# Moving the q/k normalisation of the next head pair ahead of a step's softmax work on VectorE

## The edit

In the loop over the steps on VectorE, the two `normed_qk` calls of the next head pair move from behind `g_normed(g + 1)` and `g_biased(g + 2)` to ahead of them. This concerns steps 4, 12 and 20. The lists of the other engines, the waits, buffers and instructions stay the same.

```diff
             for g in range(GSTEPS):
                 i, t = g // 8, g % 8
                 more = i + 1 < H // 2
+                if t == 4 and more:
+                    normed_qk(i + 1, 0)
+                    normed_qk(i + 1, 1)
                 if g + 1 < GSTEPS:
                     g_normed(g + 1)
                 if g + 2 < GSTEPS:
                     g_biased(g + 2)
-                if t == 4 and more:
-                    normed_qk(i + 1, 0)
-                    normed_qk(i + 1, 1)
                 if t == 0 and 0 < i:
                     pooled_lo(i - 1)
```

## What the kernel has to compute

```python
def forgetting_attention(q, k, v, f_logit, q_g, k_g):
    q = rms_norm(q, q_g)
    k = rms_norm(k, k_g)
    scale = 1.0 / math.sqrt(dh)
    c = jnp.cumsum(jax.nn.log_sigmoid(f_logit), axis=1)
    ...
        s = jnp.einsum("bhqd,bhkd->bhqk", q_blk, k_h) * scale
        s = s + cq_blk[..., :, None] - c_k[:, :, None, :]
        s = jnp.where(mask[None, None], s, -jnp.inf)
        p = jax.nn.softmax(s, axis=-1)
        return jnp.einsum("bhqk,bhkd->bhqd", p.astype(v_h.dtype), v_h)
```

## The kernel as it stood

| | |
|---|---|
| median of 3 | 1921.61 us (1918.61 to 1921.88) |
| profiled execution | 1921.88 us, span 1920.1 us |
| mean granted TensorE clock | 0.963 of full speed |
| busy: TensorE matmul | 1831.0 us, 95% |
| busy: VectorE | 1187.4 us, 62% |
| busy: ScalarE | 912.5 us, 48% |
| chain that ended last | PE 85%, DVE 6%, issue 4%, ACT 3% |
| the 32 steps | about 767 to 915 us of the span |

### Its profile

How to read it: one execution, slowest core, us unless ns; L and a number is a source line. 1 busy time by engine, 2 the same in 40 slices (tenths; PEclk the granted TensorE clock), 3 DMA queues, 4 the chain that set the end, 5 groups by cost and what they waited for, 6 DMA issues and landing times.

```text
span 1920.1 us, 26165 instructions
## 1 busy us (share of the span) xinstructions
PE 1831.0 (95%) x8550; PEld 1424.5 (74%) x8550; DVE 1187.4 (62%) x1834; ACT 912.5 (48%) x1386; POOL 186.6 (10%) x219
## 2 busy tenths in 40 slices
PE   7999889899999959999999999999996999999999
PEld 5777667778888737666688888887773778888887
DVE  6777774589889653445466666224898566666422
ACT  4566641378888643554444444214663544444311
POOL 0000000222232100001000000000774000000000
PEclk8999988599999969999999999999998999999999
DMA  9433141699999552111223233331110223233331
GB/s 401 170 99 99 56 136 51 235 325 382 375 383 379 189 187 66 34 45 34 77 78 108 88 99 98 110 94 59 64 62 28 67 67 108 88 99 98 110 98 55
DMA packets 72786, 259.21 MB, mean 135 GB/s; under 512 B 10256, under 2 KB 10384, under 8 KB 71440
## 3 DMA queue, kind: packets, MB, share of 16 engines
q1 hardware_dynamic: 67536, 247.85, 37.4%
q0 software_dynamic: 4608, 8.40, 1.2%
q10 hardware_dynamic: 576, 2.10, 0.3%
HBM read 254.11 MB, written 12.58 MB: 139 GB/s over the span
## 4 chain that ended last, share of the span: by engine, by line
PE 85%; DVE 6%; issue 4%; ACT 3%; DMA 1%; DVEq 0%; SPq 0%; POOL 0%; ACTq 0%; POOLq 0%
PE ps L959 18%; PE ps L961 18%; PE ps L960 18%; PE ps L1141 3%; PE ps L1142 3%; PE ps L1143 3%; PE ps L936 2%; PE ps L1020 1%; DVE ps L2143 1%; PE ps L1161 1%; PE ps L1162 1%; PE ps L1163 1%; PE ps L1041 1%; PE ps L979 1%; PE ps L1197 1%
## 5 line engine op out<-in xcount | busy, mean ns | idle before, releaser
L959 PE MATMUL ps<-h_hi,w_hi 128*128 128x512 f32 x1184 | 473.9, 400 | 0.7 <-DVE x L1732 0.5
L961 PE MATMUL ps<-h_hi,w_lo 128*128 128x512 f32 x1184 | 461.9, 390 | 0.0
L960 PE MATMUL ps<-h_lo,w_hi 128*128 128x512 f32 x1184 | 461.6, 390 | 0.0
L123 DVE TENSOR_TENSOR w_lo<-raw,w_hi 128x1024 fp32r<-128x1024 f32 x212 | 266.4, 1260 | 195.8 <-ACT w_hi L118 190.5
L118 ACT ACTIVATE w_hi<-raw 128x1024 fp32r<-128x1024 f32 x212 | 221.4, 1049 | 210.2 <-PE ps L961 168.6
L959 PEld LDWEIGHTS ps<-h_hi,w_hi 128*128 128x128 f32 x1184 | 222.5, 188 | 75.8 <-issue 31.6
L961 PEld LDWEIGHTS ps<-h_hi,w_lo 128*128 128x128 f32 x1184 | 222.4, 188 | 47.8
L960 PEld LDWEIGHTS ps<-h_lo,w_hi 128*128 128x128 f32 x1184 | 222.6, 188 | 46.6 <-issue 2.9
L2086 DVE SCALAR_TENSOR_TENSOR tmp<-ps,param,tmp 128x511 f32<-128x511 f32 (+1 forms) x176 | 131.9, 749 | 133.4 <-ACT tmp L847 121.4
L162 DVE TENSOR_TENSOR w_lo<-ring,w_hi 128x1024 fp32r<-128x1024 f32 x128 | 149.8, 1220 | 31.8 <-ACT w_hi L158 31.6
L847 ACT ACTIVATE tmp<-ps,param 128x512 f32<-128x512 f32 x88 | 68.5, 779 | 179.5 <-PE ps L961 179.5
(11 more groups left out here) (306 smaller groups left out, 2818.4 us busy)
## 6 DMA issues: line engine op xcount, KB each, us to landing
ring<-in_w_m SPq DMA_DIRECT2D x192, 512.0 KB, 5.4
raw<-in_w_b SPq DMA_DIRECT2D x180, 512.0 KB, 3.5
raw<-in_w_a SPq DMA_DIRECT2D x32, 512.0 KB, 3.8
ada_late<-in_ada_b SPq DMA_DIRECT2D x32, 512.0 KB, 4.6
ada<-in_ada_a SPq DMA_DIRECT2D x8, 1024.0 KB, 17.0
y_tok<-y_dram SPq DMA_DIRECT2D x8, 512.0 KB, 7.2
x<-in_x SPq DMA_DIRECT2D x2, 1024.0 KB, 5.5
h_dram<-h_tok ACTq DMA_DIRECT2D x4, 512.0 KB, 3.2
```

The costliest lines, as they stand in the source:

```text
L123: dve.tensor_tensor(self.lo[:, s, :], self.raw[:, s, :], self.hi[:, s, :].bitcast(F32), ALU.subtract).then_inc(self.lo_done, 1)
L959: pe.matmul(dst, hi, a_hi, start=first, stop=False, skip_group_check=True)
L960: pe.matmul(dst, hi, a_lo, start=False, stop=False, skip_group_check=True)
L961: return pe.matmul(dst, lo, a_hi, start=False, stop=last, skip_group_check=True)
```

## On the chip

The edit cost 0.92% of the run time.

The changed kernel took 1939.69 us in the median of 6 runs (1930.69 to 1940.71), the kernel before 1919.14 us in its 6 (1916.89 to 1921.88). The ratio is 1.0092, with a 95% interval of 1.0078 to 1.0107: slower by 17.7 us (15.0 to 20.5, the interval times 1919.14). The two medians lie further apart, by 20.6 us: five of the six runs are at 1939.36 us or above, while all 23 executions of the changed kernel on record have a mean of 1937.2 us. The profiled execution has a span of 1938.8 us, 18.7 more than before.

A forecast was written before the change was run, and what follows sets the result against it. The prediction took TensorE as the limit where the change acts, with VectorE having no lead there. Three places at 3.14 us give 9.4 us, so 1921.6 + 9.4 = 1931.0 us, range 1926.5 to 1935.0.

The forecast's parts named there:

- VectorE has no lead, so what holds it back holds back TensorE: In step 4 TensorE's transposes start 0.17 us after running dry, waiting for VectorE, so VectorE's delay passes on.
- The reciprocal starts 3.14 us later, because the two products wait for ScalarE's root factors: In step 4, VectorE's reciprocal moves from 795.22 to about 798.36, behind both products, and the transposes from 795.80 to about 798.94.
- Three places make 9.4 us, and nothing gives it back: At the three moved executions, 3.14 us each add 9.4 us; dense TensorE has hardly any idle time to recover it.
- A gap of three microseconds could lower the clock and add some microseconds: Behind the gaps, the granted clock could fall for a while, adding some microseconds; outside the sum, it bounds the range above.
- TensorE may have slack behind the places: Behind each place, TensorE slack might take up most of the delay, leaving time near 1922 us; within 0.2% had chance 0.09.

## Looking back

### Why the prediction was right about the late start and still too low

The main cause of the measured 17.7 us is a standstill of TensorE at three places, which is paid twice: once as the late start, and once as half clock for the work behind it. Each of the first two costs 6.2 us (44.18 and 44.11 us to the next place, where it had been 37.94 and 37.91), the third 6.8 up to the end of the attention. With other matmuls laid into the standstill, and VectorE and ScalarE left in the new order, a place cost 3.06 us, the clock stayed at 1.00, and the kernel took 1929.4 us instead of 1939.69.

The forecast was 1931.0 us, in a range of 1926.5 to 1935.0: a base of 1921.6 us and three late starts of 3.14 us. The kernel before measured 1919.14 us in the median of its six runs, so the rise was missed by more than the times tell: 9.4 us forecast, 17.7 measured. Its steps, one by one:

- **VectorE has no lead, so what holds it back holds back TensorE.** Right. The transposes had waited 0.17 us for VectorE and now waited 3.25, 3.26 and 3.26 us.
- **The reciprocal starts 3.14 us later, because the two products wait for ScalarE's root factors.** Right: TensorE's next transposes came 3.1 us late. VectorE's wait for ScalarE grew from 0.46 to 1.66 us, with 0.67 us for the first product and about as much for the second behind it. With only the first product moved, the standstill was 2.58 us.
- **Three places make 9.4 us, and nothing gives it back.** Right for this term. With the standstill filled, so that only the late start was left, the kernel took 8.4 us more (5.2 to 11.7), and the attention stage was 163.7 us long (764.7 to 928.4) against 155.0, which is 8.7 us. What is missing from 9.4 was won back behind the third place, where the delay to the end of the stage was 2.6 us.
- **A gap of three microseconds could lower the clock and add some microseconds.** This is the step that failed. It was named as a possibility and left out of the sum, and the upper bound of 1935.0 left 4 us for it. In the profiled execution it happened at every one of the three places and cost 3.2, 3.2 and 4.1 us: the attention stage took 174.2 us, and 163.7 with the standstill filled, so the clock alone took 10.5 us, more than the late starts themselves. Late starts and clock make 8.7 + 10.5 = 19.2 us, which is what the stage grew by. That this could happen was to be seen in the trace of the kernel before: behind a wait of 2.51 us in the first attention, the granted clock was 0.50 in 252 to 256 us, with TensorE busy all the time.
- **TensorE may have slack behind the places.** Wrong but for a fraction, and it was rated unlikely: the filled kernel lost 3.06 and 3.05 us at the first two places, and 2.6 at the third. With the change at the first place only, step 4 to step 12 took 44.14 us and the whole kernel 5.4 us more.

The Trainium skill (TensorE: Matmul & The Clock Gate, "HAM oscillation — how this bites in real kernels") describes this pattern: a wait lets the clock fall and the next batch of matmuls starts at the lower one, again at each wait, and the penalty is half of the throttled time. The trace agrees on the size: behind the first place the clock was 0.50 for 6 us and 0.79 over the next 2, which gives an estimated loss of 6 x 0.5 + 2 x 0.21 = 3.4 us by that rule, near the 44.18 - 41.00 = 3.2 measured from the distances; behind the third, 9 us at 0.50 give an estimated 4.5, against 4.1 measured. It agrees on the order of events only at the third place, where the clock fell within the wait. At the first two the matmuls began again at full clock, and it fell 1.7 and 1.9 us later.

What stays open is why a slow stretch is long or short. Read in windows of half a microsecond, these are the ten places, in the traces of four kernels, at which moved products held TensorE up and the clock fell (the cost is the time to the next place, or from the third to the end of the stage, over that of the kernel before):

| kernel, place | standstill, us | clock fell, seen from the restart of TensorE | slow stretch, us | cost, us |
|---|---|---|---|---|
| changed, first | 3.25 | 1.7 us after | 6.8 | 6.2 |
| changed, second | 3.26 | 1.9 us after | 6.8 | 6.2 |
| changed, third | 3.26 | 1.2 us ahead | 10.2 | 6.8 |
| gap half filled, first | 1.88 | 1.4 us after | 6.8 | 6.2 |
| gap half filled, second | 1.90 | 1.6 us after | 6.8 | 6.2 |
| gap half filled, third | 1.89 | 1.9 us after | 6.8 | 5.8 |
| one product moved, first | 2.58 | 0.1 us after | 10.2 | 7.1 |
| one product moved, second | 2.60 | 0.6 us ahead | 10.2 | 6.8 |
| one product moved, third | 2.60 | 2.4 us after | 6.8 | 5.1 |
| changed at first place only | 3.24 | 1.3 us after | 6.8 | 6.2 |

Both lengths occur behind standstills of the same length. The stretch is long where the clock fell during the standstill or at its end, and short where it fell 1.3 us or more behind it; what decides when it falls, no run here shows. The runs of the changed kernel spread from 1930.69 us, with a mean granted clock of 0.967, to 1940.71 us with 0.962, and the other four of the six lie at 1939.36 us or above with 0.958 to 0.962. A slow stretch of changing length, or one that is missing at a place, would do that, but each kernel has one profile here, so it is not shown.

### What to carry to other kernels

In a stage where the matrix engine is dense, put work that waits for a late producer behind the work that the matrix engine waits for next, in the list of the engine that does both; its own urgency decides nothing, as the scores that read these products come two steps later. When a change leaves the matrix engine standing for some microseconds, price the granted clock as a term of the sum: look in the trace at hand for a stretch behind a wait of like length, and read how long the clock stayed at half. Take it as a range, since here the same wait lowered the clock in one trace and not in another. Busy share does not show this loss, since an engine at half clock counts as fully busy.

### What the runs showed of the hardware

- A standstill of 1.88 us in otherwise dense work was enough at three of three places in one trace: behind the first the clock then read 0.52 and 0.62 in the next two windows of 4 us. With 0.52 to 0.54 us it stayed at 1.00, three times of three.
- The same standstill can do it in one execution and not in another. In the first attention a wait of 2.57 us was followed by a granted clock of 1.00 (236 to 240 us) in the trace before, and by 0.78 in the trace after, though nothing there was edited.
- The fall often comes late. After 3.25 us of standstill the clock was still 1.00 when matmuls began again at 796.28, and 0.50 from about 798 to 804. It fell while TensorE was busy without a break, so the row with the low clock need not be the row with the gap. At seven of ten places it fell 1.3 to 2.4 us behind the restart, at three within the standstill or 0.1 us behind it.
- A shorter gap was not always cheaper: with 2.58 us instead of 3.25 the first place cost 45.07 - 37.94 = 7.1 us instead of 6.2, because the clock was low for 10.2 us instead of 6.8. Over the three places the two traces lost the same, 19.0 and 19.2 us.
- A standstill is not all that comes before a low clock. In the kernel before it was 0.50 from 316 to 328 us, with TensorE busy 4.00 of 4.00 us in each window since 304; it was running 64 matmuls of 128x20, back to back, when the clock fell.
